# Attention on one core: where the rotary exchanges are issued, and where the last turn stands among the projections

## The chip, the cores and the metric

The program runs on one core of a Trainium2 chip. The metric is the device time of one execution in microseconds (us), taken as the median of several runs. Engines are named as the profile names them: PE is TensorE (PEld its weight loads), DVE is VectorE, ACT is ScalarE, POOL is GpSimd, SP is SyncE. ACTq and SPq are the DMA issues of ACT and SP.

## What is computed

The reference is a two-part transformer. A first block (gated linear recurrences and a retrieval layer of 16384 experts) gives x of 512 tokens by 1024. A second block of two layers follows, and the change lies in it alone. Each layer normalises 512 latent and 256 context tokens, projects them, and runs three attention branches over all 768 keys, then merges the branches with sigmoid gates, and ends in a convolutional feed-forward part:

```python
ya, ya_c = diff_attention(pl[0:3], pc[0:3], cos64, sin64, lam[l], g_diff[l], lam_init, ctx_out)
yb, yb_c = mla(pl[3:6], pc[3:6], cos_b, sin_b, g_cq[l], w_uq[l], g_ckv[l], w_ukv[l], ctx_out)
yw, yw_c = window_gqa(pl[6:9], pc[6:9], cos64, sin64, sink[l], ctx_out)
```

Queries (and in diff_attention the keys) of the 512 latent tokens are turned by axial rotary embedding: with x1, x2 the two halves of a head's rotated dimensions, the result is x1 cos - x2 sin and x2 cos + x1 sin. `ctx_out` holds in the first layer only: there the 256 context tokens are queries too. All of it is float32; most products of the kernel are made from a high and a low part of each factor (three matmuls).

## The kernel before, in words

**Stages.** Layer 0 and layer 1 each run three attentions in the order full (`mla`), differential (`diff`), window. They are called F0, D0, W0 and F1, D1, W1 here. Each has 4 groups; a group has two score maps and 6 items in layer 0 (4 blocks of 128 latent queries, 2 of context queries) or 4 items in layer 1. Channels lie on the 128 partitions, tokens along the free dimension.

**An item** goes through all engines: PE makes the scores of both maps (`scores_pe`, L3033) in PSUM; DVE takes the row minimum (`weigh_dve`, L3052, for the window L3049 with mask and sink); ACT takes the exponential and its sum (`weigh_act`, L3065); DVE and, in F and W, POOL divide by the sum (`normalise_dve` L3081 to L3092, `normalise_pool` L3100); PE transposes the weights, "the turn" (`turn_pe`, L3115), twice in F and W, where `A.turns` is 2, and once in D; ACT copies the turned weights to SBUF (`turned_act`, L3122); PE multiplies them with v (`apply_pe`, L3142). The engines run one item apart: on PE, item i's scores stand ahead of the turn of item i-1 and v's products of item i-2.

**Slots.** While group g's items run, the projections of group g+1 are made in three slots of each item. `Attention.slots` cuts each projection ("piece": q0, k0 for the latent tokens, q1, k1 for the context, v0 to v2) into units of a few matmuls, and the planner `place` deals these to the slots by cost and by a last allowed slot. All pieces of groups 1 to 3 go through one PSUM bank (`A.bank`), so a piece's first matmul waits for ACT to have copied out the piece before it (`bank_free_pe`). On PE an item is: scores, the first turn if there are two, slot 0, v's products, slot 1, the last turn, slot 2. ACT and DVE follow the same order. After a piece's last unit `piece_act` copies it to SBUF (`load_act`, L3216). In groups 1 to 3 of F, slot 1 is empty in both kernels. Group 0's pieces are made one after another ahead of the items, in seven banks.

**Rotation.** Behind the copy of q0 (and k0 in D) ACT issues DMAs that exchange the two halves of each head (`rotate_issue`, L3360: four of 32 rows in D and W, two of 16 rows in F). POOL multiplies q by the cosines in place (`rotate_pool`, L3377), DVE multiplies the exchanged copy by the sines (`rotate_dve`, L3367) and adds (L3370). `rotations_at` puts these `ROTATE_SLOTS` (2) slots behind the piece. Scores of the group wait for it ("roped"). The window's and the full attention's shared key is already turned another way: `rope_pe` (L2748) multiplies by a permutation matrix, DVE takes the sines from PSUM (`rope_dve`, L2755, L2758), POOL the cosines (`rope_pool`, L2765).

**Weights.** SP's program is one long loop: `fill_raw` waits until PE is through with the tile four places earlier and loads the next 1 MB tile (L177). ACT and DVE split it (`turn_act` L203, `turn_dve` L218) when the piece that needs it comes up.

Of the kernel before, what the change touches and what calls it, by code (L numbers as in the profile page):

```python
# [165 lines left out]
def fill_raw(k, n):  # L166
# [2610 lines left out]
ROTATE_SLOTS = 2  # L2777
# [39 lines left out]
class Attention:  # L2817
# [126 lines left out]
def attention_pe(k, A):  # L2944
# [7 lines left out]
    for i in range(n + 2):  # L2952
# [269 lines left out]
def diff_plan(k, A):  # L3222
# [56 lines left out]
def diff_piece_pe(k, A, g, p, u, of):  # L3279
# [9 lines left out]
    if w[0] == "v":  # L3289
# [14 lines left out]
def diff_piece_act(k, A, g, p):  # L3304
# [15 lines left out]
    else:  # L3320
# [236 lines left out]
def mla_turnable(A, g):  # L3557
    return (0, 3)
# [20 lines left out]
def mla_piece_pe(k, A, g, p, u, of):  # L3579
# [10 lines left out]
    if w[0] == "v":  # L3590
# [14 lines left out]
def mla_piece_act(k, A, g, p):  # L3605
# [13 lines left out]
    else:  # L3619
# [4 lines left out]
        if w == "q0":  # L3624
            rotate_issue(a, s[0], A.swap[h % 2], (64, 96), 16, f"swapped_{h % 2}", (tag, w, h),
# [1163 lines left out]
```

## Time and profile before

| | |
|---|---|
| median of three runs | 5129.85 us (5121.60, 5129.85, 5131.74) |
| the profiled execution's own time | 5121.26 us |
| its span in the trace | 5120.0 us, 1.3 us less |
| PE busy | 4837.5 us, 94% of the span |
| DVE, ACT, POOL busy | 3059.8, 1925.1, 1282.0 us |
| chain that ended last, by engine | PE 81%, DVE 8%, ACT 5%, DMA 3%, POOL 2%, issue 2% |
| the chain's steps of at least 1% that are not a weight product (L269) | L3033 3%, L3142 2%, L3115 2%, "DMA swap<-q" 1%, others |

The profile is one execution. Its first part gives the busy time of each engine; the table by stretch gives the same for chosen microseconds, with its columns being first and last us, length, then for PE, PEld, DVE, ACT and POOL the busy time and the instructions, then PEclk, the clock granted to TensorE as a share of 2.4 GHz, the DMA engines' share and GB/s; the groups by line give for each line of the kernel the busy time, the mean of one instruction in ns, and behind the bar the idle time of the engine just before them with what ended it; the timeline lists instructions in order of time, and its square brackets hold the idle time before and the releaser.

### The profile page before, as it was taken

What the parts mean: (1) busy time and instruction counts of PE and PEld (TensorE: products, weight loads), DVE (VectorE), ACT (ScalarE), POOL (GpSimd) and SP (SyncE); (2) the same over time, 40 slices, a digit from 0 to 9 for tenths busy, and PEclk for the clock granted to TensorE, in tenths of its full rate; (3) what the DMA queues carried; (4) which work ended last, traced back from release to release, by engine and by line L of the source; (5) the groups of instructions that cost most, each with busy time, mean ns of one, the idle gap of its engine ahead of it and who ended that gap; (6) DMA issues with size and microseconds to landing.
All of it is one profiled execution on the core that took longest, in us unless ns stands there. A gap on an engine that the chain in (4) does not pass through costs nothing.

```text
span 5120.0 us, 66473 instructions
## 1 busy us (share of the span) xinstructions
PE 4837.5 (94%) x27061; PEld 4091.2 (80%) x27061; DVE 3059.8 (60%) x5156; ACT 1925.1 (38%) x2868; POOL 1282.0 (25%) x1009
## 2 busy tenths in 40 slices
PE   7998989998899999999899999999999899989999
PEld 6887878788779899898678886788888678757787
DVE  4544455779947998986543535356667534444555
ACT  3444522233943333333452425232223443342332
POOL 1111000026835766662220013100000210120000
PEclk8999999999999999999899999999999899989999
DMA  4111114422468899995102110222332112203222
GB/s 162 50 51 62 34 54 161 157 92 83 182 237 307 338 345 352 342 340 189 62 15 78 40 63 30 75 78 108 114 117 92 45 56 65 73 30 103 91 91 74
DMA packets 162943, 644.38 MB, mean 126 GB/s; under 512 B 14400, under 2 KB 64592, under 8 KB 112080
## 3 DMA queue, kind: packets, MB, share of 16 engines
q1 hardware_dynamic: 112528, 467.97, 25.2%
q0 software_dynamic: 42400, 161.66, 8.5%
q10 hardware_dynamic: 7712, 10.49, 0.8%
q8 instruction: 216, 3.54, 0.3%
q14 instruction: 87, 0.71, 0.0%
HBM read 596.04 MB, written 36.70 MB: 124 GB/s over the span
## 4 chain that ended last, share of the span: by engine, by line
PE 81%; DVE 8%; ACT 5%; DMA 3%; POOL 2%; issue 2%; ACTq 1%; DVEq 0%; SPq 0%; POOLq 0%
PE banks L269 68%; PE banks L3033 3%; PE banks L3142 2%; PE banks L3115 2%; DVE oa L2275 1%; PE banks L1022 1%; ACT P L3065 1%; DMA X<-ctxT_in 1%; DMA swap<-q 1%; PE banks L395 1%; PE banks L954 1%; DVE low L218 1%; ACT high L203 1%; PE banks L1013 1%; PE banks L348 1%
## 5 line engine op out<-in xcount | busy, mean ns | idle before, releaser
L218 DVE TENSOR_TENSOR low<-raw,high 128x2048 fp32r<-128x2048 f32 (+2 forms) x333 | 730.0, 2193 | 691.5 <-ACT high L203 670.7
L269 PE MATMUL banks<-UH,high 128*128 128x512 f32 (+2 forms) x2816 | 1043.6, 371 | 32.9 <-DVE UL L510 12.3
L269 PE MATMUL banks<-UL,high 128*128 128x512 f32 (+2 forms) x2816 | 1015.0, 360 | 0.0
L269 PE MATMUL banks<-UH,low 128*128 128x512 f32 (+2 forms) x2816 | 1014.4, 360 | 0.0
L203 ACT ACTIVATE high<-raw 128x2048 fp32r<-128x2048 f32 (+3 forms) x341 | 620.0, 1819 | 689.9 <-PE banks L269 341.1
L269 PEld LDWEIGHTS banks<-UH,high 128*128 128x128 f32 (+1 forms) x2816 | 533.7, 190 | 141.8 <-issue 49.3
L269 PEld LDWEIGHTS banks<-UH,low 128*128 128x128 f32 (+1 forms) x2816 | 533.9, 190 | 88.5 <-issue 0.2
L269 PEld LDWEIGHTS banks<-UL,high 128*128 128x128 f32 (+1 forms) x2816 | 534.4, 190 | 78.0 <-issue 0.7
L269 PE MATMUL banks<-UpH,high 128*128 128x384 f32 (+1 forms) x1152 | 396.6, 344 | 5.8 <-POOL low L231 5.0
L269 PE MATMUL banks<-UpH,low 128*128 128x384 f32 (+1 forms) x1152 | 395.4, 343 | 0.0
L269 PE MATMUL banks<-UpL,high 128*128 128x384 f32 (+1 forms) x1152 | 395.3, 343 | 0.0
L269 PE MATMUL banks<-high,actH 128*128 128x512 f32 x768 | 303.9, 396 | 10.7 <-DVE actL L2510 10.7
L269 PE MATMUL banks<-low,actH 128*128 128x512 f32 x768 | 303.7, 395 | 0.0
L269 PE MATMUL banks<-high,actL 128*128 128x512 f32 x768 | 303.4, 395 | 0.0
L2475 POOL TENSOR_TENSOR ge<-ge,gt 128x384 f32<-128x384 f32 x128 | 197.2, 1541 | 345.6 <-ACT ge L2452 326.8
L4295 POOL TENSOR_TENSOR cv<-cv 128x768 f32<-128x768 f32 (+1 forms) x44 | 69.0, 1568 | 823.9 <-DVE cv L4251 823.9
L3033 PE MATMUL banks<-k,q 64*128 64x256 f32 (+4 forms) x864 | 211.1, 490 | 32.0 <-DVE q L3370 27.0
L3065 ACT ACTIVATE P<-banks,cols 128x768 f32<-128x768 f32 (+3 forms) x240 | 183.5, 769 | 131.2 <-DVE cols L3052 115.8
L269 PEld LDWEIGHTS banks<-UpH,high 128*128 128x128 f32 x1152 | 217.1, 188 | 14.3 <-issue 6.5
L3122 ACT ACTIVATE PT<-banks 128x768 f32<-128x768 f32 (+3 forms) x200 | 134.9, 674 | 235.7 <-PE banks L3115 208.1
L269 PEld LDWEIGHTS banks<-UpL,high 128*128 128x128 f32 x1152 | 217.1, 188 | 7.5
L3052 DVE TENSOR_REDUCE cols<-banks 128x1 f32<-128x768 f32 (+1 forms) x160 | 131.8, 847 | 152.0 <-PE banks L3033 151.8
(424 smaller groups left out, 9786.6 us busy)
## 6 DMA issues: line engine op xcount, KB each, us to landing
raw<-uT_in SPq DMA_DIRECT2D x64, 1024.0 KB, 6.2
raw<-ev_in SPq DMA_DIRECT2D x64, 1024.0 KB, 7.9
raw<-up_in SPq DMA_DIRECT2D x44, 1024.0 KB, 4.8
raw<-ada_in SPq DMA_DIRECT2D x40, 1024.0 KB, 4.8
gd<-stage SPq DMA_DIRECT2D x12, 2048.0 KB, 6.7
gt<-gd SPq DMA_DIRECT2D x32, 768.0 KB, 12.9
side<-ada_in SPq DMA_DIRECT2D x24, 1024.0 KB, 10.0
raw<-gate_in SPq DMA_DIRECT2D x24, 1024.0 KB, 4.8
```

Of the source, the lines that this page charges most:

```text
L203: a.e.activation(k.high[i % SPL][:, 0:w], k.raw[j % RAW][:, 0:w], ACT.Copy).then_inc(*a.inc("w_hi", j))
L218: v.e.tensor_tensor(k.low[j % RAW][:, 0:w], k.raw[j % RAW][:, 0:w], k.high[i % SPL][:, 0:w].bitcast(F32), ALU.subtract).then_inc(*v.inc("w ...
L269: ins = pe.e.matmul(out, x, y, start=start and i == 0 and j == 0, stop=stop and i == n - 1 and j == 2)
L348: ins = pe.e.matmul(s.sums[:, o:o + 1], s.sq[i % len(s.sq)][:, c * 128:(c + 1) * 128], k.ones[:, 0:1], start=(i == 0 and c == 0), stop=(j ...
L2475: g.e.tensor_tensor(s3, s3, k.gt[j % 2][:, :, (n % 2) * 2 + i, :], ALU.mult).then_inc(*g.inc("weighed", (n, i)))
L3033: ins = pe.e.matmul(k.W[1 + j][:, at:at + n], Q[lo:hi, q * 128:(q + 1) * 128], K[lo:hi, k0:k0 + n], start=True, stop=True)
L3052: v.e.tensor_reduce(nb, src, AX_X, ALU.min).then_inc(*v.inc("bias", (tag, i, j)))
L3065: a.e.activation(A.P[i % 2][j][:, 0:width], src, ACT.Exp, bias=nb, scale=-1.0, accum_out=r).then_inc(*a.inc("exp", (tag, i, j)))
L3115: ins = pe.e.transpose(k.W[3][:, x * 128:(x + 1) * 128], A.P[i % 2][j][:, x * 128:(x + 1) * 128], k.ident[:])
L3122: a.e.activation(A.turned(i, j)[:, 0:nt, :], k.W[3][:, 0:nt * 128].rearrange("p (t k) -> p t k", t=nt), ACT.Copy).then_inc(*a.inc("turned_ ...
L3142: ins = pe.e.matmul(k.B[0][lo:lo + dv, c0:c0 + 128], H.v[:, kt, v0:v0 + dv], A.turned(i, j)[:, x, :], start=(x == 0), stop=(x == len(keys) ...
L4295: g.e.tensor_tensor(va[:, 0:w], va[:, 0:w], ga[:, 0:w], ALU.mult).then_inc(*g.inc("ffn_prod", (l, j)))
```

## The change

Three things are changed in the attentions, and the planner's limits with them.

1. The exchange DMAs of groups 1 to 3 are issued by SP. `fill_raw` calls `exchange_sp` with the tile whose slot it is about to wait for, and that issues the exchanges of the groups projected from this tile, each behind a wait for the copy of q0 (or k0). ACT issues none.
2. Group 0 has no exchange: it gets new pieces "rq" (and "rk" in D), one product each with the permutation matrix, and is turned as the shared keys are. The pieces' order is q0, k0, rq, rk, k1 and so on in D; q0, k0, rq, k1 for each head in F; q0, rq, q1 in W.
3. The second run of projections (slot 1) stands behind the last turn, which follows v's products directly, on PE and ACT; DVE normalises before slot 1.
4. `ROTATE_SLOTS` is 3, and the last allowed slot of a piece that is rotated is two earlier.

```diff
@@ fill_raw
         if j >= RAW:
+            exchange_sp(k, k.plan[j - RAW][0])
             if j - RAW in k.number:
                 sp.wait_ge("mm", ("tile", k.number[j - RAW]))
@@
-ROTATE_SLOTS = 2
+ROTATE_SLOTS = 3
@@ Attention.slots
-                units += [((p, u, n), c, "act", slots + 3 if w[0] == "v" or w == "q1" else slots) for u in range(n)]
+                units += [((p, u, n), c, "act", slots + 3 if w[0] == "v" or w == "q1" else slots - 2 * (p in self.turnable(self, g)))
+                          for u in range(n)]
@@ attention_pool
-    for p in A.turnable(A, 0):
-        A.rotate_pool(k, A, 0, p)
+    for p in range(A.count(A, 0)):
+        A.first_pool(k, A, p)
@@ attention_pe
         if 2 <= i:
             apply_pe(k, A, i - 2)
-        if i < n:
-            slot_pe(k, A, i, 1)
         if 1 <= i <= n:
             turn_pe(k, A, i - 1, A.turns - 1)
         if i < n:
+            slot_pe(k, A, i, 1)
             slot_pe(k, A, i, 2)
@@ attention_act
         if 2 <= i:
             attended_act(k, A, i - 2)
-        if i < n:
-            slot_act(k, A, i, 1)
         if 1 <= i <= n:
             turned_act(k, A, i - 1, A.turns - 1)
         if i < n:
+            slot_act(k, A, i, 1)
             slot_act(k, A, i, 2)
@@ attention_dve
     for p in range(A.count(A, 0)):
         A.piece_dve(k, A, 0, p)
-    for p in A.turnable(A, 0):
-        A.rotate_dve(k, A, 0, p)
     for i in range(n):
         weigh_dve(k, A, i)
         slot_dve(k, A, i, 0)
+        normalise_dve(k, A, i)
         slot_dve(k, A, i, 1)
-        normalise_dve(k, A, i)
         slot_dve(k, A, i, 2)
@@ diff_pieces
-    return ["q0", "k0", "k1"] + (["q1"] if A.ctx_out else []) + (["v0", "v1", "v2"] if g % 2 == 0 else [])
+    return ["q0", "k0"] + (["rq", "rk"] if g == 0 else []) + ["k1"] + (["q1"] if A.ctx_out else []) + (["v0", "v1", "v2"] if g % 2 == 0 else [])
@@ diff_piece_pe
+    if w[0] == "r":
+        x = A.sets[g % 2]["qk".index(w[1])]
+        pe.wait_ge("loaded", (tag, w[1] + "0", g))
+        pe.e.matmul(bank, k.r64[:], x[:, 0:TX], start=True, stop=True).then_inc(*pe.inc("mm", ("rope", (tag, w[1], g))))
+    elif w[0] == "v":
@@ diff_piece_act (the same in mla_piece_act and window_piece_act)
-        if w[1] == "0":
-            rotate_issue(a, A.sets[g % 2][x], A.swap[x], (0, 128), 32, f"swapped_{x}", (tag, w, g),
-                         (tag, w[0], g - 1) if g else None, (tag, w[0], g))
@@ new
+def diff_exchange_sp(k, A, g):
+    tag = A.tag
+    for x, w in enumerate("qk"):
+        rotate_issue(k.sp, A.sets[g % 2][x], A.swap[x], (0, 128), 32, f"swapped_{x}", (tag, w + "0", g),
+                     (tag, w, g - 1) if g > 1 else None, (tag, w, g))
+def exchange_sp(k, tile):
+    if tile[1] == "dqk" and tile[2]:
+        diff_exchange_sp(k, k.layers[tile[0]].A[1], tile[2])
+    elif tile[1] == "uqkv":
+        for g in (2 * tile[2], 2 * tile[2] + 1):
+            if g:
+                mla_exchange_sp(k, k.layers[tile[0]].A[0], g)
+    elif tile[1] == "wq":
+        for g in (2 * tile[2], 2 * tile[2] + 1):
+            if g:
+                window_exchange_sp(k, k.layers[tile[0]].A[2], g)
```

`mla_pieces`, `window_pieces` and their piece functions are changed like those of D: "rq" is a product with `r96` or `r64`, `rope_dve` and `rope_pool` follow it, `mla_exchange_sp` and `window_exchange_sp` issue as above, and the `turnable` lists are empty for group 0.

## Rows read from the trace of the kernel before

**Rows 1.** Table by stretch: W0, F1, D1 and W1 (columns above).

```profile
3072.00:3215.00 143.00, 130.60 (x961) 97.06 (x961) 71.23 (x229) 79.30 (x214) 43.09 (x29) 0.95 0.09 27
4019.00:4140.00 121.00, 107.27 (x683) 75.32 (x685) 59.65 (x85) 62.91 (x113) 41.10 (x21) 0.94 0.06 18
4223.00:4375.00 152.00, 144.41 (x907) 118.54 (x908) 75.31 (x108) 56.38 (x92) 13.94 (x11) 0.99 0.20 64
4484.00:4612.00 128.00, 104.11 (x718) 75.25 (x717) 56.39 (x157) 61.55 (x144) 35.92 (x21) 0.88 0.11 34
```

**Rows 2.** Groups by line, stretch of W1 (4484 to 4612 us), PE.

```profile
L3033 PE MATMUL banks<-k,q 64*128 64x256 f32 (+1 forms) x128 | 24.5, 507 | 18.5 <-DVE q L3370 18.5
L3115 PE MATMUL banks<-ident,P 128*128 128x128 f32 x144 | 23.3, 291 | 4.7 <-ACT PT L3122 4.7
```

**Rows 3.** Timeline of W1, last item of its second group: start, duration, engine.

```profile
4541.91 1.14 PE L3033 MATMUL banks<-k,q 64*128 64x256 f32 x8
...
4543.72 0.59 ACT L3216 ACTIVATE q<-banks 128x512 f32<-128x512 f32 x1
...
4544.34 2.44 ACTq L3360 DMA_DIRECT2D swap<-q  x4
...
4547.68 0.74 PE L3115 MATMUL banks<-ident,P 128*128 128x128 f32 x5 [2.68 <-ACT PT L3122]
...
4548.20 0.69 DVE L3367 TENSOR_TENSOR swap<-swap,sin 128x512 f32<-128x512 f32 x1 [0.58 <-DMA swap<-q]
...
4550.91 0.81 PE L3033 MATMUL banks<-k,q 64*128 64x256 f32 x2 [2.50 <-DVE q L3370]
```

**Rows 4.** DMA issues of W1: KB each, median us from issue to landing.

```profile
swap<-q ACTq DMA_DIRECT2D x16, 64.0 KB, 2.5
```

**Rows 5.** Timeline of W1's first group.

```profile
4490.92 0.60 ACT L3216 ACTIVATE q<-banks 128x512 f32<-128x512 f32 x1 [4.26 <-PE banks L269]
...
4498.57 0.80 PE L3033 MATMUL banks<-k,q 64*128 64x256 f32 x2 [7.03 <-DVE q L3370]
```

**Rows 6.** Timeline of W0's shared key, turned by a product.

```profile
3072.54 1.02 PE L2748 MATMUL banks<-k,r 128*128 128x512 f32 x2
...
3073.59 0.70 DVE L2755 TENSOR_TENSOR banks<-banks,sin 128x512 f32<-128x512 f32 x1 [6.47 <-PE banks L2748]
...
3075.05 0.69 DVE L2758 TENSOR_TENSOR k<-k,banks 128x512 f32<-128x512 f32 x1 [0.76 <-POOL k L2765]
```

**Rows 7.** Timeline: first scores of W0, F0 and F1.

```profile
3086.55 0.81 PE L3033 MATMUL banks<-k,q 64*128 64x256 f32 x2 [3.92 <-DVE q L3370]
...
2515.72 0.67 PE L3033 MATMUL banks<-k,q 96*128 96x512 f32 x1 [1.51 <-DVE q L3370]
...
4030.84 1.19 PE L3033 MATMUL banks<-k,q 96*128 96x512 f32 x1 [3.06 <-DVE q L3370]
```

**Rows 8.** Groups by line, stretch of D1 (4223 to 4375 us), PE.

```profile
L3033 PE MATMUL banks<-k,q 64*128 64x512 f32 (+1 forms) x112 | 23.5, 508 | 4.2 <-ACT P L3065 3.4 <-ACT v L3216 0.8
```

**Rows 9.** Groups by line, stretch of W0 (3072 to 3215 us), PE.

```profile
L3115 PE MATMUL banks<-ident,P 128*128 128x128 f32 x172 | 28.4, 286 | 8.5 <-DVE P L3086 4.6 <-ACT PT L3122 3.8
```

**Rows 10.** F1: who waited for whom: total, times, longest; then its timeline.

```profile
PEld banks L269 <- ACT k L3216: 7.2, 7, 1.8
...
4041.42 0.68 DVE L3367 TENSOR_TENSOR swap<-swap,sin 32x512 f32<-32x512 f32 x1 [2.90 <-DMA swap<-q]
...
4044.69 1.82 DVE L3052 TENSOR_REDUCE cols<-banks 128x1 f32<-128x768 f32 x2
4045.47 0.87 PE L3115 MATMUL banks<-ident,P 128*128 128x128 f32 x6 [2.06 <-POOL P L3100]
```

**Rows 11.** Timeline of D1: the copy of a piece, and the next piece's first product.

```profile
4295.28 0.60 ACT L3216 ACTIVATE q<-banks 128x512 f32<-128x512 f32 x1 [3.73 <-PE banks L269]
...
4295.93 0.50 PE L269 MATMUL banks<-UH,high 128*128 128x512 f32 x1
```

**Rows 12.** Table by stretch (columns as in rows 1): W1, a group's first item.

```profile
4522.70:4530.50 7.80, 7.80 (x44) 5.75 (x44) 3.45 (x13) 2.90 (x8) 3.13 (x2) 0.61 0.00 0
```

More of the change, by code:

```diff
@@ L3334, in diff_piece_dve, with diff_first_pool @@
             lam_dve(k, A)
-    if diff_pieces(A, g)[p] == "v0":
+    w = diff_pieces(A, g)[p]
+    if w == "v0":
         turn_dve(k)
+    if w[0] == "r":
+        rope_dve(k, A, A.sets[g % 2]["qk".index(w[1])], 128, A.bank(k, g, p), (A.tag, w[1], g))
+def diff_first_pool(k, A, p):
+    w = diff_pieces(A, 0)[p]
+    if w[0] == "r":
+        rope_pool(k, A, A.sets[0]["qk".index(w[1])], 128, (A.tag, w[1], 0))
+def diff_exchange_sp(k, A, g):
[3 more added lines that the diff above has]
+                     (tag, w, g - 1) if g > 1 else None, (tag, w, g))
 def diff_rotate_dve(k, A, g, p):
@@ L3551, in mla_pieces @@
     for h in (2 * g, 2 * g + 1):
-        out += [("q0", h), ("k0", h), ("k1", h)]
+        out += [("q0", h), ("k0", h)] + ([("rq", h)] if g == 0 else []) + [("k1", h)]
     out += [("q1", h) for h in (2 * g, 2 * g + 1) if A.ctx_out]
@@ L3572, in mla_read_pe @@
     w, h = mla_pieces(A, g)[p]
-    if w[0] == "v":
+    if w == "rq":
+        pe.wait_ge("roped", (A.tag, "q", h))
+    elif w[0] == "v":
         pe.wait_ge("loaded", (A.tag, "v", g // 2, w))
@@ L3589, in mla_piece_pe @@
     bank_free_pe(k, A, g, p)
-    if w[0] == "v":
+    if w == "rq":
+        pe.wait_ge("loaded", (tag, "q0", h))
+        pe.e.matmul(bank[0:96, :], k.r96[0:96, 0:96], A.sets[g % 2][h % 2][0][0:96, 0:TX], start=True, stop=True).then_inc(
+            *pe.inc("mm", ("rope", (tag, "q", h))))
+    elif w[0] == "v":
         i = int(w[1])
@@ L3623, in mla_piece_act @@
                  -A.scale if w[0] == "q" else 1.0)
-        if w == "q0":
-            rotate_issue(a, s[0], A.swap[h % 2], (64, 96), 16, f"swapped_{h % 2}", (tag, w, h),
-                         (tag, "q", h - 2) if g else None, (tag, "q", h))
 def mla_piece_dve(k, A, g, p):
@@ L3631, in mla_piece_dve, with mla_first_pool, mla_exchange_sp @@
         turn_dve(k)
+    w, h = mla_pieces(A, g)[p]
+    if w == "rq":
+        rope_dve(k, A, A.sets[g % 2][h % 2][0], 96, A.bank(k, g, p), (A.tag, "q", h))
+def mla_first_pool(k, A, p):
+    w, h = mla_pieces(A, 0)[p]
+    if w == "rq":
+        rope_pool(k, A, A.sets[0][h % 2][0], 96, (A.tag, "q", h))
+def mla_exchange_sp(k, A, g):
+    tag = A.tag
+    for h in (2 * g, 2 * g + 1):
+        rotate_issue(k.sp, A.sets[g % 2][h % 2][0], A.swap[h % 2], (64, 96), 16, f"swapped_{h % 2}", (tag, "q0", h),
+                     (tag, "q", h - 2) if g > 1 else None, (tag, "q", h))
 def mla_rotate_dve(k, A, g, p):
@@ L3723, in window_keys_dve, with window_pieces @@
     v.wait_ge("sinks", A.l)
-def window_pieces(A):
-    return ["q0"] + (["q1"] if A.ctx_out else [])
+def window_pieces(A, g):
+    return ["q0"] + (["rq"] if g == 0 else []) + (["q1"] if A.ctx_out else [])
 def window_turnable(A, g):
-    return (0,)
+    return (0,) if g else ()
 def window_count(A, g):
-    return len(window_pieces(A))
+    return len(window_pieces(A, g))
 def window_units(A, g, p):
-    w = window_pieces(A)[p]
-    return {"q0": (8, 7), "q1": (4, 7)}[w]
+    w = window_pieces(A, g)[p]
+    return {"q0": (8, 7), "q1": (4, 7), "rq": (1, 8)}[w]
 def window_read_pe(k, A, g, p):
-    k.pe.wait_ge("loaded", (A.tag, window_pieces(A)[p], g))
+    w = window_pieces(A, g)[p]
+    if w == "rq":
+        k.pe.wait_ge("roped", (A.tag, "q", g))
+    else:
+        k.pe.wait_ge("loaded", (A.tag, w, g))
 def window_piece_pe(k, A, g, p, u, of):
     pe, tag = k.pe, A.tag
-    w, bank = window_pieces(A)[p], A.bank(k, g, p)
+    w, bank = window_pieces(A, g)[p], A.bank(k, g, p)
     if g % 2 == 0 and p == 0 and u == 0:
@@ L3753, in window_piece_pe @@
         bank_free_pe(k, A, g, p)
+    if w == "rq":
+        pe.wait_ge("loaded", (tag, "q0", g))
+        pe.e.matmul(bank, k.r64[:], A.qs[g % 2][:, 0:TX], start=True, stop=True).then_inc(*pe.inc("mm", ("rope", (tag, "q", g))))
+        return
     region = BOTH[int(w[1])]
-    last = g % 2 and p == len(window_pieces(A)) - 1
+    last = g % 2 and p == len(window_pieces(A, g)) - 1
     ins = project_part(k, bank[:, 0:region[1]], A.tile, KC, 128 * (g % 2), k.U, region, u, of)
@@ L3764, in window_piece_act @@
     a, tag = k.act, A.tag
-    w, bank = window_pieces(A)[p], A.bank(k, g, p)
+    w, bank = window_pieces(A, g)[p], A.bank(k, g, p)
     if g % 2 == 0 and p == 0:
@@ L3769, in window_piece_act @@
         a.wait_ge("mm", (tag, "s", A.last(g - 2), 1))
+    if w == "rq":
+        return
     c0, n = BOTH[int(w[1])]
     load_act(k, A, bank, n, 128, A.qs[g % 2][:, c0:c0 + n], ((tag, w, g), (tag, "q", g)), (tag, w, g))
-    if w == "q0":
-        rotate_issue(a, A.qs[g % 2], A.swap[0], (0, 128), 32, "swapped_0", (tag, w, g), (tag, "q", g - 1) if g else None, (tag, "q", g))
     if g == 0 and p == 0:
@@ L3780, in window_piece_dve, with window_first_pool, window_exchange_sp @@
         turn_dve(k)
+    if window_pieces(A, g)[p] == "rq":
+        rope_dve(k, A, A.qs[g % 2], 128, A.bank(k, g, p), (A.tag, "q", g))
+def window_first_pool(k, A, p):
+    if window_pieces(A, 0)[p] == "rq":
+        rope_pool(k, A, A.qs[0], 128, (A.tag, "q", 0))
+def window_exchange_sp(k, A, g):
+    tag = A.tag
+    rotate_issue(k.sp, A.qs[g % 2], A.swap[0], (0, 128), 32, "swapped_0", (tag, "q0", g),
+                 (tag, "q", g - 1) if g > 1 else None, (tag, "q", g))
 def window_rotate_dve(k, A, g, p):
```

23 lines of the change are left out of this document (13 added, 10 removed).

## The prediction

> **What bounds the kernel now.** I read the page first (PE is busy 94% of the span), then a table by stretch for the attentions, which alone are changed. D1 is nearly full of PE work: 144.4 of 152 us [rows 1]. F1 (107.3 of 121), W0 (130.6 of 143) and above all W1 (104.1 of 128) are not, and there the granted clock is below 1 as well: 0.88 in W1, 0.95 in W0, 0.94 in F1. A PE that waits and a half clock are what the change can win back. PE's ideal work hardly changes.
>
> Next I asked what ends PE's waits in those stretches. In W1 the scores (L3033) wait 18.5 us for DVE's last rotary step, and the turns (L3115) 4.7 us for ACT's copy of the turn before [rows 2]. Rows 3 show one such place, the last item of a group. Its scores start at 4541.91, q's copy ends at 4544.31, then ACT spends 2.44 us on four issues. ACT can copy no turned weights meanwhile, and PE's second turn waits 2.68 us. DVE gets the exchanged half at 4548.20, 3.9 us after the copy, and since the rotation stands in slot 1, ahead of `normalise_dve` in DVE's order, everything behind it is late too. The next group's scores start at 4550.91 after another 2.50 us of waiting. So of 9.0 us PE works 9.0 - 2.68 - 2.50 = 3.8.
>
> **First groups (ten products for ten exchanges).** A product with the permutation matrix takes PE 1.02 us; the sum with the sines is done at 3075.74, 3.2 us after the product's start at 3072.54 [rows 6]. There are two in each F and D, one in each W.
> - W1: q's copy ends at 4491.52, the scores start at 4498.57 [rows 5], 7.05 us later. The product can start at the copy's end, 3.2 us go by, plus 0.1 to start: gain 3.7.
> - W0: PE still has q1 to project, so the 3.2 us are hidden; the scores then wait for q1's copy only, 0.8 as D's for v [rows 8]. 3.92 [rows 7] becomes 1.02 + 0.8: gain 2.1.
> - F0 and F1: products 2 x 1.02, then 0.8 for v's copy, in place of waits of 1.51 and 3.06 [rows 7]: loss 1.3, gain 0.2. A part at half clock would add up to 2 us (the upper end).
> - D0 and D1: the stretch is full and its wait of 0.8 is v's copy, not the rotation: 2 x 2.04 lost, 4.1.
>
> Sum: -3.7 - 2.1 + 1.3 - 0.2 + 4.1 = -0.6 us.
>
> **Exchanges by SP, and three slots.** ACT loses all its issues. SP's issue has no row here; I take ACT's 0.61 each (2.44 for four), so the exchanged half still lands 3.9 us after the copy; a shorter issue would gain up to 2 us a place, and a longer one lose as much. What is queued behind SP's new waits is the weight load of four tiles on, and behind that ACT's split of it; it is delayed by at most a copy and four issues, about 3 us, and the tile is used a group or more later. That wait is hidden; uncovered it would be 3 us once a tile.
> - W1, three changes of group. Giving the planner's rule the new limits by hand, q0's last unit moves from item 2, slot 2 to item 2, slot 0, and the rotation to item 3, slot 0. The copy then comes after item 2's exponentials, some 0.6 us before item 3; landing at 3.4 us of item 3, rotated 2.6 us later (4548.20 to 4550.81 in rows 3 by the same steps, POOL's cosines between), so the next scores start at 6.1 instead of 9.0. Over PE's 3.8 us of work 2.3 us of wait stay per change. One change also has the split of a new tile, 1.9 us, ahead of the copy. Old waits: 18.5 + 4.7 - 7.0 = 16.2 [rows 2, 5]; left 3 x 2.3 + 1.9 = 8.8: gain 7.4.
> - W0: three changes whose turns wait 8.5 us [rows 9], half for DVE's normalising, which stands behind the rotation, half for ACT. With the rotation in slot 2, behind the normalising, both go; late next is the row minimum of the following item, which now stands behind the rotation. I leave 0.5 a change: gain 7.0. The bounds are 0 and 8.5.
> - F1: the rotation in slot 2 of item 0 stands ahead of the next item's row minimum: it starts at 4041.42, the minimum only at 4044.69, and the next turn has waited 2.06 us; then the next piece waits for ACT's copy of k, 7.2 us in all [rows 10]. The planner's rule now gives item 1, slot 0, behind the minimum. I take two thirds of 7.2, so 5.0; ends 0 and 9. F0 has this pattern in one group of three: 1.5. Its other waits stand behind the exponentials and stay.
> - D: PE has other work during most of it; of the 3.4 us for the exponential [rows 8] I take half, 1.7.
>
> Sum: -7.4 - 7.0 - 5.0 - 1.5 - 1.7 = -22.6 us.
>
> **The last turn ahead of slot 1.** In F slot 1 is empty, so nothing moves on PE. In W the turn loses one unit of cover, against POOL's normalising and ACT's copy of the first turn. Both are mostly done when v's products end; I take 0.8 in all. In D the turn used to stand between a piece that ends in slot 1 and one that begins in slot 2, and covered the copy between them: the copy ends at 4295.88 and the next product starts at 4295.93 [rows 11]. With the turn gone to the front, PE waits for the copy, about 0.65 us. The planner's costs are unchanged, and by its rule this happens once in D0 and four times in D1: 5 x 0.65 = 3.3. Sum +4.1 (0 to 5).
>
> **Clock.** After each change of group W1's first item runs at a granted clock of 0.61 with PE busy throughout, 7.8 us [rows 12]. By rows 1 the stretches at 1.2 GHz make 2 x 0.12 x 128 = 31 us in W1 and 2 x 0.05 x 143 = 14 in W0. Full clock would save at most half of these, 22 us; nothing would be saved if the gaps left still lower the clock. With half to two thirds of the waits gone I take a quarter, 6 us.
>
> **A rule of the skill.** At a change of group ACT's four issues take 2.44 us [rows 3], and the median issue takes 2.5 us to land [rows 4]. The Trainium skill (DMA: Bandwidth & Descriptors, Issuing engines are not separate DMA queues) says that the queues share the same engines, and that issuing from several engines saves only the issue time, usually small against the DMA. Here it is not small, so the trace does not bear out "small"; by the rule the share of SP in the sum would be near nothing, and the time the second rival's.
>
> **Sum.** -0.6 - 22.6 + 4.1 - 6 = -25 us. The profiled execution took 5121.3 us, the median of the runs is 5129.85, 8.6 more; a change in few stretches moves both alike. So 5096 for the profile, 5105 for the median.
>
> **Rivals.**
> 1. The clock holds at 2.4 GHz in the windows: another 8 to 16 us, near 5093. For it: the half clock follows the waits in W1. Against: 2 us of wait stay at each change. Chance 0.2.
> 2. The wait only moves. DVE now waits for the landing ahead of the next row minimum (W0) or ahead of the normalising (W1), and the window gains nothing at its changes. What is left is -0.6 - 5.0 - 1.5 - 1.7 + 4.1 = -5, so 5125. That the change does not do what it says is in it: SP may stand at a tile's wait when q is ready. For it: the landing takes as long as before. Against: the tile ahead is released in the group before, and q0 is ready two slots earlier in W1. Chance 0.15.
> 3. Slower. The products stand on PE's path in the first groups, each with a wait for the copy that feeds it, while PE has no gap to lose; at half clock in F and W the ten cost 10 x 2.04, with the bank's waits 4.1 more, and if the changes of group win less than these 24 us together, time is lost. At a gain of 10 from all the rest: +14, 5144. Against: 8 of the 10 follow a full stretch of products, and in W the wait they replace is 4 to 7 us. Chance 0.07.
>
> **How the numbers follow.** The forecast (gain 15 to 35) has 0.58. Runs of this kernel spread over 10 us, so about 0.2% (10 us) is what can be told from no change. Faster by more: the forecast, rival 1 and nothing of the others, 0.78. Within 0.2%: rival 2, 0.15. Slower: 0.07. The range 5086 to 5124 takes in the forecast's own 5095 to 5115, the greater part of rival 1 and the better half of rival 2; the unknown issue time (up to 2 us at six window changes, 12 us) lies within it.
>
> **What would show it.** In the profile after: no ACTq issue of swap; W1's L3033 wait for DVE near 7 us instead of 18.5, first scores 3.3 us after q's copy; W0's L3115 wait near 2; PEclk of W1 above 0.9; in D1 new waits of PE's L269 for ACT q, k and v near 0.65 each; F1's wait for k's copy near 2. It would be wrong if the issue on SP were much longer, if the rotation still set the window's scores, or if the first groups of F and D lost more than 6 us.

## The result, and the profile after

The changed kernel takes 5090.47 us (median of 4 runs, 5087.62 to 5094.91) against 5128.05 us for the kernel before (median of 4 runs): a ratio of 0.9929, 95% interval 0.9912 to 0.9946, so 37.6 us less by the medians. The forecast was 5105 with 5086 to 5124 as its range.

The profiled execution took 5094.91 us, 26.4 us less than that of before. For the kernel before it was at the lower end of the runs (5121.26 us), for the changed kernel at the upper end. The table by stretch takes out what lies outside the attentions. Its stretches are those of [rows 1], with F0 and D0 beside them, and both ends are moved with the weight tiles, so that what lies between F0 and D0, F1 and D1, D1 and W1 has the same length in both. F0 begins at 2508.33 instead of 2504: the 4.3 us were lost ahead of the attentions, in code that is the same in both kernels.

Before, the two stretches that [rows 1] leaves out, and the sum over all six (columns as there):

```profile
2504.00:2630.00 126.00, 117.38 (x808) 86.24 (x809) 63.26 (x112) 74.41 (x156) 44.05 (x26) 0.96 0.06 18
2757.00:2950.00 193.00, 189.44 (x1260) 156.58 (x1259) 102.04 (x173) 81.49 (x162) 14.97 (x11) 1.00 0.16 50
...
sum 863.00, PE 793.21 PEld 608.99 DVE 427.88 ACT 416.04 POOL 193.07; mean PE 132.20 PEld 101.50 DVE 71.31 ACT 69.34 POOL 32.18
```

After, F0, D0, W0, F1, D1, W1 in this order, and the sum:

```profile
2508.33:2631.57 123.24, 116.87 (x811) 84.83 (x810) 63.17 (x112) 74.11 (x156) 44.65 (x26) 0.97 0.06 17
2758.56:2953.61 195.05, 191.21 (x1264) 157.90 (x1263) 105.85 (x173) 81.31 (x162) 12.93 (x11) 1.00 0.14 47
3077.08:3208.32 131.24, 126.25 (x963) 93.72 (x963) 72.80 (x229) 78.86 (x214) 42.50 (x29) 1.00 0.09 27
4011.74:4124.08 112.34, 105.37 (x685) 73.55 (x687) 55.98 (x85) 63.06 (x113) 40.41 (x21) 0.97 0.06 19
4207.09:4358.21 151.12, 144.18 (x921) 118.45 (x922) 78.83 (x109) 57.68 (x93) 12.48 (x11) 1.00 0.19 61
4467.18:4585.05 117.87, 103.67 (x720) 74.93 (x720) 56.09 (x157) 61.03 (x144) 34.92 (x21) 0.91 0.11 34
sum 830.86, PE 787.54 PEld 603.39 DVE 432.73 ACT 416.06 POOL 187.88; mean PE 131.26 PEld 100.56 DVE 72.12 ACT 69.34 POOL 31.31
```

The reader is to see two things. The six stretches lost 32.1 us, nearly all in W0 (11.8), W1 (10.1) and F1 (8.7); D0 grew by 2. And the loss is of two kinds. Length less PE's busy time is what PE waited: 69.8 us before, 43.3 after, 26.5 less. PE's busy time fell by 5.7 although ten products were added. These cost, by the groups by line of the whole run after (rope products of F, of D's k and q, and of W):

```profile
L3627 PE MATMUL banks<-q,r 96*96 96x512 f32 x8 | 5.6, 796 | 0.0
L3812 PE MATMUL banks<-q,r 128*128 128x512 f32 x4 | 2.3, 644 | 0.1
L3294 PE MATMUL banks<-k,r 128*128 128x512 f32 x4 | 2.2, 640 | 0.0
L3294 PE MATMUL banks<-q,r 128*128 128x512 f32 x4 | 2.0, 592 | 0.0
```

That is 12.1 us (two records for each product), so the work that both kernels do takes 17.8 us less of PE's time. Most of this is the clock, by PEclk: W0 went from 0.95 to 1.00, F1 from 0.94 to 0.97, D1 from 0.99 to 1.00, W1 from 0.88 to 0.91. A part, 2 to 6 us, belongs to the new order of the products ("The old order" below).

What is left of the waits named in [rows 2, 5, 9], by the groups by line of PE, first in W1, then in W0:

```profile
L3116 PE MATMUL banks<-ident,P 128*128 128x128 f32 x144 | 24.7, 303 | 3.6 <-DVE P L3087 3.6
L3034 PE MATMUL banks<-k,q 64*128 64x256 f32 (+1 forms) x128 | 22.6, 473 | 9.8 <-issue 7.2 <-DVE q L2759 2.7
```

```profile
L3116 PE MATMUL banks<-ident,P 128*128 128x128 f32 x172 | 28.7, 286 | 4.0 <-POOL P L3101 3.4 <-ACT PT L3123 0.5
L3034 PE MATMUL banks<-k,q 64*128 64x256 f32 (+1 forms) x160 | 27.1, 428 | 1.0 <-ACT q L3214 0.6 <-ACT P L3066 0.3
```

(Line numbers are one higher than before.) In W1 the scores still wait 9.8 us, 2.7 of it in the first group and 7.2 at two changes of group; "issue" is put there for want of a record, and the timeline shows what it is. The first of the two changes:

```profile
4494.14 0.60 ACT L3214 ACTIVATE q<-banks 128x512 f32<-128x512 f32 x1
...
4494.76 2.41 SPq L3393 DMA_DIRECT2D swap<-q  x4
...
4498.65 0.69 DVE L3400 TENSOR_TENSOR swap<-swap,sin 128x512 f32<-128x512 f32 x1 [1.35 <-DMA swap<-q]
4498.70 1.76 POOL L3410 TENSOR_TENSOR q<-q,cos 128x512 f32<-128x512 f32 x1 [2.02 <-DMA swap<-q]
...
4500.56 0.69 DVE L3403 TENSOR_TENSOR q<-q,swap 128x512 f32<-128x512 f32 x1 [1.22 <-POOL q L3410]
...
4501.36 1.35 PE L3034 MATMUL banks<-k,q 64*128 64x256 f32 x8 [2.94 <-issue]
```

SP takes 2.41 us for four issues, as ACT did (2.44), and the exchanged half is there 3.9 us after the copy, as before. The scores start 0.1 us after DVE's last step: the rotation still ends this wait.

### The profile page after: what moved, and what is told of

It is laid out like the page before. It is cut to its first block, busy times and chain, and to the rows that moved or that the text cites. A ratio compares the mean times of both kernels' runs of the same rounds, so it can differ in the third digit from the quotient of the medians.

```text
span 5093.2 us, 66469 instructions
## 1 busy us (share of the span) xinstructions
PE 4836.6 (95%) x27081; PEld 4093.0 (80%) x27081; DVE 3065.1 (60%) x5156; ACT 1924.9 (38%) x2868; POOL 1268.1 (25%) x1009
## 4 chain that ended last, share of the span: by engine, by line
PE 83%; DVE 7%; ACT 5%; DMA 2%; issue 2%; POOL 1%; SPq 0%; DVEq 0%; ACTq 0%; POOLq 0%
PE banks L270 69%; PE banks L3034 3%; PE banks L3143 2%; PE banks L3116 2%; DVE oa L2276 1%; PE banks L1023 1%; ACT P L3066 1%; DMA X<-ctxT_in 1%; PE banks L396 1%; PE banks L955 1%; ACT high L204 1%; PE banks L1014 1%; PE banks L349 1%; DVE low L219 1%; DVE nt L521 1%
## 5 line engine op out<-in xcount | busy, mean ns | idle before, releaser
L270 PEld LDWEIGHTS banks<-UpH,low 128*128 128x128 f32 x1152 | 217.0, 188 | 5.8
## 6 DMA issues: line engine op xcount, KB each, us to landing
gt<-gd SPq DMA_DIRECT2D x32, 768.0 KB, 13.5
```

Of the source, the lines that this page charges most:

```text
L270: ins = pe.e.matmul(out, x, y, start=start and i == 0 and j == 0, stop=stop and i == n - 1 and j == 2)
```

## The experiments

Ten kernels ran, four to eleven times each, beside the kernel before. The table gives the length of the six stretches, cut as above, and the median (before: 5128 to 5130 beside every group of runs; the row of before gives the first). One profiled execution reads a stretch to about 1 us in D and W0, and less well in F and W1, where the clock varies (last section). The expectations of the first four runs give stretches whose ends were cut up to 1.3 us shorter.

| run | F0 | D0 | W0 | F1 | D1 | W1 | sum | median | ratio |
|---|---|---|---|---|---|---|---|---|---|
| before | 126.0 | 193.0 | 143.0 | 121.0 | 152.0 | 128.0 | 863.0 | 5128.05 | 1 |
| changed | 123.2 | 195.1 | 131.2 | 112.3 | 151.1 | 117.9 | 830.9 | 5090.47 | 0.9929 |
| ACT issues | 123.8 | 195.0 | 134.6 | 112.5 | 150.8 | 114.3 | 831.1 | 5090.85 | 0.9925 |
| exchange in group 0 | 122.6 | 192.6 | 134.2 | 114.0 | 148.2 | 119.7 | 831.3 | 5094.66 | 0.9933 |
| old order | 123.5 | 194.3 | 133.1 | 113.0 | 148.8 | 116.9 | 829.5 | 5092.05 | 0.9928 |
| two slots, old limits | 125.3 | 194.9 | 131.7 | 125.9 | 155.4 | 122.7 | 855.9 | 5114.81 | 0.9971 |
| three slots, old limits | 123.8 | 194.7 | 131.5 | 110.8 | 151.0 | 119.1 | 830.9 | 5092.15 | 0.9929 |
| before + slots and limits | 122.8 | 192.1 | 138.7 | 115.4 | 148.1 | 116.8 | 833.9 | 5095.83 | 0.9935 |
| before + SP issues | 126.0 | 192.4 | 146.8 | 122.0 | 151.9 | 123.8 | 862.7 | 5124.05 | 0.9992 |
| D as before | 123.3 | 192.7 | 131.2 | 112.8 | 145.8 | 116.7 | 822.5 | 5084.91 | 0.9916 |
| and W1 earlier | 123.8 | 192.9 | 131.8 | 112.9 | 145.8 | 113.1 | 820.1 | 5082.51 | 0.9909 |
| and D1 earlier | 123.8 | 192.8 | 131.0 | 112.1 | 144.8 | 113.0 | 817.5 | 5079.54 | 0.9897 |

### Each part undone alone

**ACT issues again.**

```diff
@@ fill_raw
-            exchange_sp(k, k.plan[j - RAW][0])
@@ window_piece_act (the same in diff_piece_act and mla_piece_act)
+    if w == "q0" and g:
+        rotate_issue(a, A.qs[g % 2], A.swap[0], (0, 128), 32, "swapped_0", (tag, w, g), (tag, "q", g - 1) if g > 1 else None, (tag, "q", g))
```

> The changed kernel with one part undone: the exchanges of groups 1 to 3 are issued by ACT again, right behind the copy of q0 or k0. Theory: the 2.4 us of four issues stand ahead of ACT's exponentials and copies of turned weights; the exchanged half lands as late as by SP. W1's stretch (117.9 us in the changed kernel) grows by 4 to 7, W0's (131.4) by 2 to 4, F and D by 0 to 2 each: 8 to 14 us in all, time near 0.995 of the kernel before. Rival (the issuing engine does not matter, only the landing does): no stretch grows by over 1 us, time near 0.993.

Measured: 0.9925 (0.9912 to 0.9939), the stretches 0.2 us longer in sum. Moving the issue to SP gains nothing in the whole, as the rival has it; by stages neither expectation holds, for W0 is 3.4 us longer and W1 3.6 shorter. In W0 the turns wait for ACT again, as in [rows 9]; in W1 PE waits for ACT's copies of turned weights at the three changes in place of DVE's rotation. W0's turns first, then W1's turns and scores:

```profile
L3115 PE MATMUL banks<-ident,P 128*128 128x128 f32 x172 | 29.0, 289 | 7.2 <-ACT PT L3122 6.4 <-POOL P L3100 0.8
```

```profile
L3115 PE MATMUL banks<-ident,P 128*128 128x128 f32 x144 | 24.8, 304 | 9.0 <-ACT PT L3122 8.9
L3033 PE MATMUL banks<-k,q 64*128 64x256 f32 (+1 forms) x128 | 20.0, 429 | 2.7 <-DVE q L2758 2.7
```

In W1 the wait only moved: 11.7 us by ACT's issues against 13.4 by SP's. It seems that the exchange lands and is turned while ACT issues, so that PE pays once either way; no run parts the two.

**Group 0 by exchanges.**

```diff
@@ window_pieces
-    return ["q0"] + (["rq"] if g == 0 else []) + (["q1"] if A.ctx_out else [])
+    return ["q0"] + (["q1"] if A.ctx_out else [])
@@ exchange_sp
-            if g:
-                window_exchange_sp(k, k.layers[tile[0]].A[2], g)
+            window_exchange_sp(k, k.layers[tile[0]].A[2], g)
```

(and the same in D and F, with `rotate_pool` and `rotate_dve` for group 0)

> The changed kernel with one part undone: group 0 is turned by exchanges too (by SP's queue), and the ten products are gone. Theory: W1's and W0's stretches grow by 3 to 4 and 2 us (in W1 the first scores stand 7 us behind q's copy again, 3.8 in the changed kernel), D0 and D1 shrink by 2 each, F0 and F1 by 1 and 0: the total moves by less than 3 us either way, near 0.993. Rival (the products cost more than the exchanges, since PE has no gap to lose in F and D): faster by over 5 us, near 0.992 or less. Rival on the other side (the products are where the gain is): slower by over 8 us, 0.9945 or more.

Measured: 0.9933 (0.9919 to 0.9946), 0.4 us more in the sum. The theory holds in the sum and in the signs, less well in the sizes: W0 and W1 lose 3.0 and 1.9, D0 and D1 win 2.5 and 3.0, F0 wins 0.7 and F1 loses 1.7. In W1 PE waits 3.2 us more, and the wait of [rows 5] is back:

```profile
L3036 PE MATMUL banks<-k,q 64*128 64x256 f32 (+1 forms) x128 | 21.6, 456 | 13.1 <-DVE q L3405 7.0 <-issue 6.1
```

**The old order.**

```diff
@@ attention_pe (the same in attention_act)
         if 2 <= i:
             apply_pe(k, A, i - 2)
+        if i < n:
+            slot_pe(k, A, i, 1)
         if 1 <= i <= n:
             turn_pe(k, A, i - 1, A.turns - 1)
         if i < n:
-            slot_pe(k, A, i, 1)
             slot_pe(k, A, i, 2)
@@ attention_dve
-        normalise_dve(k, A, i)
         slot_dve(k, A, i, 1)
+        normalise_dve(k, A, i)
```

> The changed kernel with one part undone: slot 1 stands ahead of the last turn again on PE and ACT, and ahead of the normalising on DVE. Theory (the order costs, in D above all, by the bank's waits between slots 1 and 2): D1's stretch (149.8) shrinks by 2.6, D0's (195.0) by 0.6, W0's and W1's by 0.4 each: 4 us faster, near 0.992. Rival (the order is what frees the window's turns, since DVE normalises ahead of a slot in which a split or a rotation may stand): W0 and W1 grow by 2 to 4 us each and the whole is 2 to 6 us slower, near 0.994.

Measured: 0.9928 (0.9914 to 0.9942), 1.3 us less in the sum, so the time cannot tell. D1 wins 2.4 us as the theory has it: PE's waits there for ACT's copies of q, k and v fall from 3.1 to 0.3. W0 loses 1.9, the rival's size, but not by the rival's mechanism: with three slots the rotation stands behind the normalising in either order, and the turns of W0 wait 1.1 us here against 4.0 in the changed kernel. All of PE's waits in W0 are 2.8 us against 5.0; what is longer is its busy time, 130.3 against 126.3. The table by stretch of W0 in the old order, then UH,high, one of the three products of high and low parts that make a weight product, in the old and in the new order:

```profile
3076.87:3209.98 133.11, 130.33 (x963) 96.75 (x963) 72.74 (x229) 79.08 (x214) 42.52 (x29) 0.99 0.08 27
```

```profile
L270 PE MATMUL banks<-UH,high 128*128 128x256 f32 (+1 forms) x95 | 38.2, 403 | 0.0
```

```profile
L270 PE MATMUL banks<-UH,high 128*128 128x256 f32 (+1 forms) x95 | 35.5, 373 | 0.0
```

The other two products differ by only 0.3 us each (32.4 against 32.1 and 32.2), so 2.4 of these 2.7 us are not the clock. A run of weight products begins with UH,high, and in the old order the turn parts the products of an item into two runs. Over all six stretches the old order has 6.9 us less of waits and 5.6 more of busy time: the new order trades one for the other.

**Two slots and the old limits; then three slots and the old limits.**

```diff
-ROTATE_SLOTS = 3
+ROTATE_SLOTS = 2
@@ Attention.slots
-                units += [((p, u, n), c, "act", slots + 3 if w[0] == "v" or w == "q1" else slots - 2 * (p in self.turnable(self, g)))
+                units += [((p, u, n), c, "act", slots + 3 if w[0] == "v" or w == "q1" else slots)
```

(the second kernel has the second hunk alone)

> The changed kernel with one part undone: ROTATE_SLOTS is 2 and the last allowed slot of a rotated piece is the old one. Theory (the place of the rotation sets the window's scores and F1's copies): W1 grows by 7 us, W0 by 2 to 4, F1 by 5, F0 by 1, D by 1 in all: 16 to 18 us slower than the changed kernel, near 0.9965. Rival (SP's issues alone already free the place, and the later slot only shifts the wait): less than 4 us in all, near 0.9935.

> The changed kernel with the old last allowed slots, ROTATE_SLOTS still 3. It parts the 26 us that both together gave. Theory (F1's and D's share is the place of the rotation alone, since the planner puts their pieces alike under both limits; W1's share is the limit): F1's stretch stays within 1.5 us of 112.3 and D1's of 151.1, W1's grows from 117.9 to 122 to 126; time 5 us above the changed kernel, near 0.994. Rival (the limit is what matters everywhere): F1 goes back towards 125, the time to 0.997.

Measured: 0.9971 (0.9961 to 0.9981), 25.0 us more in the sum, with the first; 0.9929 (0.9916 to 0.9943) and the changed kernel's sum with the second. One constant, `ROTATE_SLOTS`, carries the gain. The first theory was too small (25 us, not 16 to 18); the second held in F1 and D1 and failed in W1 (119.1, not 122 to 126) and in the time. The places of the gain are F1 (13.5 to 15 us), D1 (4.3) and F0 (2.1). The limit moves units of W1 alone, and in W1 these two kernels have the same order on every engine. So in F1 the only difference is that DVE's rotation stands behind the next item's row minimum instead of ahead of it, and POOL's behind one more normalising. The timeline of F1, two slots:

```profile
4035.45 0.68 DVE L3400 TENSOR_TENSOR swap<-swap,sin 32x512 f32<-32x512 f32 x1 [2.84 <-DMA swap<-q]
4035.50 1.77 POOL L3410 TENSOR_TENSOR q<-q,cos 96x512 f32<-96x512 f32 x1 [9.80 <-DMA swap<-q]
...
4037.26 2.20 POOL L3101 TENSOR_SCALAR P<-P,cols 128x768 f32<-128x768 f32 x1
...
4038.73 1.82 DVE L3053 TENSOR_REDUCE cols<-banks 128x1 f32<-128x768 f32 x2
...
4039.51 0.87 PE L3116 MATMUL banks<-ident,P 128*128 128x128 f32 x6 [2.06 <-POOL P L3101]
...
4044.58 4.47 PE L3034 MATMUL banks<-k,q 96*128 96x512 f32 x8
```

and of the changed kernel, three slots:

```profile
4029.57 2.20 POOL L3101 TENSOR_SCALAR P<-P,cols 128x768 f32<-128x768 f32 x1 [6.99 <-DVE cols L3084]
...
4032.06 0.96 DVE L3053 TENSOR_REDUCE cols<-banks 128x1 f32<-128x768 f32 x1 [2.59 <-PE banks L3034]
4032.36 1.26 POOL L3410 TENSOR_TENSOR q<-q,cos 96x512 f32<-96x512 f32 x1 [0.59 <-DMA swap<-q]
...
4034.34 0.68 DVE L3400 TENSOR_TENSOR swap<-swap,sin 32x512 f32<-32x512 f32 x1
4034.96 0.85 PE L3116 MATMUL banks<-ident,P 128*128 128x128 f32 x6 [0.64 <-ACT PT L3123]
...
4038.36 2.74 PE L3034 MATMUL banks<-k,q 96*128 96x512 f32 x8
```

With two slots POOL waits for the landing and turns q before it normalises, and PE's turn waits 2.06 us for that; DVE takes the minimum only after the rotation. Then the next item's eight score products, the same work, take 4.47 us instead of 2.74. That is the second part of the gain. The table by stretch for the 15 us from the start of these scores on, two slots and then three:

```profile
4044.58:4059.58 15.00, 14.82 (x97) 9.94 (x96) 7.68 (x12) 7.57 (x15) 3.98 (x3) 0.88 0.15 40
```

```profile
4038.36:4053.36 15.00, 14.81 (x103) 10.26 (x102) 8.64 (x13) 7.95 (x15) 6.45 (x4) 1.00 0.14 40
```

PE is busy for 14.8 us in both, at a granted clock of 0.88 in one and 1.00 in the other, and works through 97 matmuls and 103. For F1 as a whole, two slots and then three (with the old limits):

```profile
4014.87:4140.72 125.85, 112.89 (x685) 77.44 (x687) 57.80 (x85) 63.35 (x113) 41.73 (x21) 0.91 0.06 17
```

```profile
4010.44:4121.28 110.84, 104.07 (x685) 72.95 (x686) 55.98 (x85) 62.64 (x113) 40.46 (x21) 0.99 0.06 19
```

Of the 15.0 us, 6.2 are waits (12.96 to 6.77) and 8.8 are the clock (112.89 to 104.07 for the same 685 matmuls in the same order, 0.91 to 0.99). This is what two slots cost in the changed kernel; F1 of the kernel before (121.0 at 0.94) was better off than this F1 with two slots.

### Parts put into the kernel before

```diff
-ROTATE_SLOTS = 2
+ROTATE_SLOTS = 3
@@ Attention.slots
-                units += [((p, u, n), c, "act", slots + 3 if w[0] == "v" or w == "q1" else slots) for u in range(n)]
+                units += [((p, u, n), c, "act", slots + 3 if w[0] == "v" or w == "q1" else slots - 2 * (p in self.turnable(self, g)))
+                          for u in range(n)]
```

> The kernel before with ROTATE_SLOTS 3 and the earlier last allowed slots alone. Theory (the place of the rotation in the order of DVE is the gain; taken back from the changed kernel it cost 26 us of stretches, F1 13.5, W1 4.8, D1 4.3, F0 2.1): alone it gives 18 to 26 us, near 0.996, and F1's stretch falls from 121 to near 110. Rival (it works only together with the order in which DVE normalises ahead of slot 1): less than 12 us, 0.998 or more.

Measured: 0.9935 (0.9921 to 0.9948), 29.1 us of stretches, more than the theory's upper end, though F1 came to 115.4 and not to 110:

```profile
4018.19:4133.62 115.43, 106.84 (x685) 75.08 (x687) 56.05 (x85) 62.67 (x113) 41.27 (x21) 0.95 0.06 19
```

Against [rows 1] F1 won 5.6 us here, 5.1 of it waits (13.7 to 8.6) and hardly any clock. Without the other parts, the constant and the limits give nine tenths of the change's 32.1. W0 is where it falls short most, at 138.7 against 131.2: without the other parts its first scores still wait for the exchange, and the turns for ACT's copies behind its issues.

The other kernel is the one before with every exchange issued by SP, group 0's too (`exchange_sp` as in the change, with no condition on g).

> The kernel before with all its exchanges, group 0's too, issued by SP and nothing else changed. Theory (only the landing counts, the issuing engine does not): within 4 us of the kernel before, 0.9992 to 1.0008, W1's stretch within 3 us of 128. Rival (ACT's issues ahead of its copies of turned weights cost the old order what the new places hide): W1 and W0 together 6 to 12 us shorter, near 0.998.

Measured: 0.9992 (0.9983 to 1.0001), 0.3 us of stretches. In the sum the theory holds; W1 is 4.2 us shorter, a little beyond its bound, and W0 3.8 longer. There is the second rival of the prediction, a wait that only moves. PE's turns in W0 waited 4.6 us for DVE and 3.8 for ACT [rows 9]; now they wait for DVE alone, whose normalising stands behind the rotation, and no less:

```profile
L3119 PE MATMUL banks<-ident,P 128*128 128x128 f32 x172 | 28.6, 287 | 9.3 <-DVE P L3090 9.2
```

So in W0 the parts need each other. SP frees the turns of ACT, and that shows only once DVE's normalising stands ahead of the rotation, by the slots or by the new order, either of which does (131.7 with two slots in the new order).

### Three steps further

First D gets back the exchange in group 0 (as in the run above that has it everywhere) and the old order:

```diff
@@ attention_pe (the same in attention_act)
+        if i < n and A.turns == 1:
+            slot_pe(k, A, i, 1)
         if 1 <= i <= n:
             turn_pe(k, A, i - 1, A.turns - 1)
         if i < n:
-            slot_pe(k, A, i, 1)
+            if A.turns == 2:
+                slot_pe(k, A, i, 1)
             slot_pe(k, A, i, 2)
```

> The changed kernel, but the differential attentions keep the exchange in group 0 (by SP) and the old order of the last turn on PE and ACT. Theory (in D both parts cost and nothing is gained): D1's stretch (151.1) loses the four waits of 0.69 and its two products, 5 us, D0's (195.05) 2.5 to 3: 7 us less than the changed kernel, near 0.9915. Rival (the two parts hide one another, or D's gaps move): under 3 us less, near 0.9925.

Measured: 0.9916 (0.9903 to 0.993), 8.4 us of stretches, D1 5.3 and D0 2.3. In D both parts were a loss. D1's weight products waited for ACT's copies of k, q and v in the changed kernel (first), and hardly do here (the group of v has no wait left):

```profile
L270 PE MATMUL banks<-UH,high 128*128 128x512 f32 (+1 forms) x101 | 38.7, 383 | 3.2 <-DVE X L3963 1.5 <-ACT k L3214 1.0 <-ACT q L3214 0.7
L270 PE MATMUL banks<-high,UH 128*128 128x256 f32 x96 | 27.4, 285 | 1.4 <-ACT v L3214 1.4
```

```profile
L270 PE MATMUL banks<-UH,high 128*128 128x512 f32 (+1 forms) x101 | 38.5, 382 | 2.0 <-DVE X L3973 1.5 <-ACT k L3224 0.5
```

Then the last allowed slot of q0 in W1, and after that of q0 and k0 in D1, is one earlier (2 becomes 3 in layer 1; F1's pieces get the same limit, and the planner deals them as before).

> As the run before, and in W1 the last allowed slot of q0 is one earlier still (it ends in item 1, slot 2, and is turned in item 2, slot 2). Theory (W1's scores wait 2.9 and 4.2 us for a rotation that stands in the last item's slot 0; turned an item ahead it is hidden): W1's stretch (117.9) shrinks by another 5 to 8 us, near 0.990. Rival (with no projection left for the last two items PE has no cover there and ACT's exponentials set their pace): W1 within 2 us of 117.9 or longer, no faster than the run before.

> As the run with the early W1, and in D1 the last allowed slot of q0 and k0 is one earlier too: in groups 1 and 3 k0 ends in item 1, slot 2 and is turned in item 2, slot 2. Theory (D1's scores wait twice 1.24 us for DVE's last step on k, which stands in the last item): D1's stretch (145.75 in that run) loses 2 to 2.5 us, near 0.9905. Rival (the wait was harmless or comes back at the bank between k0 and k1, now in adjacent slots): within 1 us.

Measured: 0.9909 (0.9894 to 0.9924) with W1 3.6 us shorter, and 0.9897 (0.9882 to 0.9912) with D1 1.0 shorter again. By time neither step is told apart from the run ahead of it; the three together are 11 us below the changed kernel by the medians (5079.54), and 13.4 by the stretches. In W1 the scores' waits for the rotation at the changes of group are gone:

```profile
L3039 PE MATMUL banks<-k,q 64*128 64x256 f32 (+1 forms) x128 | 26.4, 452 | 4.7 <-DVE q L2759 2.7 <-ACT P L3071 2.1
L3121 PE MATMUL banks<-ident,P 128*128 128x128 f32 x144 | 23.7, 293 | 1.9 <-POOL P L3106 1.8
```

All PE's waits in W1 are 7.3 us instead of 13.4 in the run ahead, but only 3.6 came out of the length: the theory's 5 to 8 was too much, as PE's busy time rose by 2.4. A length of W1 is not read better than 3.6 us (last section), so it is the waits that show this step. In D1 the scores' 2.5 us of waiting for DVE's k are gone as well, and 1.0 of them came out.

## Why the prediction was right, and where not

The sign, the range and the order of size held, and so did the mechanism behind most of the sum: PE's waits for a rotation or for what stands behind it, and the half clock after them. The parts of the sum held less well, and a match of totals hides that.

- **First groups, -0.6.** Right in the sum (-0.4), by misses of about 1 us that cancel, which is luck. Against the exchange, D0 and D1 lost 2.5 and 3.0 (2.04 each in the sum), W0 and W1 won 3.0 and 1.9 (2.1 and 3.7). F0 lost 0.7 and F1 won 1.7 (1.3 lost and 0.2 won). In W1 the first scores start 3.8 us behind q's copy, not 3.3.
- **The last turn ahead of slot 1, +4.1.** Undoing it gave 1.3. D's part was right: four waits near 0.65 were named for D1, and four of 0.69 are there (D1 of the kernel before had two of 1.4 for k, which the text did not see and which are gone). The failed step is W, where the turn was to lose 0.8 of cover and nothing else was to move. It lost more, for PE's waits are 2.2 us longer in W0 and 1.4 in W1 than with the order undone; but PE's busy time in W0 is 4.1 shorter, which the text had at nothing, and W0 gained 1.9.
- **Exchanges by SP, and three slots, -22.6.** The amount was about right and the cause that the text led with was wrong. It said that ACT's 2.44 us of issues [rows 3] hold up PE; SP's issues alone gave 0.3 us, and taking them out of the change cost 0.2. The place of the rotation on DVE and POOL is nearly the whole of it in F1, D1 and W1. W0 is different: there undoing the slots costs nothing (131.7 against 131.2), the slots put into the kernel before give 4.3, SP alone gives nothing. The 11.8 takes SP's issues together with the slots or the new order, and the product of the first group (3.0). F1 was taken at 5.0 with an end at 9. For the kernel before that was right (5.6, of which 5.1 waits); in the changed kernel the same constant decides over 15.0, of which 6.2 are waits. W1 was near in its waits (8.8 left at the changes, measured 7.2 and 3.6, 10.8) but wrong on the planner's limits: they took the waits from 16.9 to 14.2 us and the length from 119.1 to 117.9.
- **The clock, -6.** This is the term that was mis-sized. PE's unchanged work takes 17.8 us less. With the order undone PE's busy time is 5.6 longer, 2.4 of it not the clock by the rows of UH,high, so 12 to 15 us is an estimate of the clock's part. Where the order was the same throughout (the slots put into the kernel before), PE's busy time fell by 9.6, from 793.2 to 783.7. The text took a quarter of the time at half clock in W0 and W1 and nothing in F. W0 won all of its half clock, and F1's clock rose too; that it falls behind waits of 2 us is what the run with two slots shows.

Without the clock the prediction's sum is -19.1. With 12 to 15 us for the clock, 17 to 20 of the measured 32.1 are left for all other terms. So these were about right in their sum, and the clock makes nearly all of the 7 us between -25 and -32.1. By the medians the gain is 37.6. The run's own profiles do not reach that: in each run here the medians show 3 to 8 us more than the stretches do, which fits a profiled execution of before that lies 7 to 9 us under its medians. The text expected both to move alike.

**The signs.** ACT issues no exchange any more, PEclk of W1 is 0.91, and the four waits of D1 are there. W1's scores wait 9.8 us where 7 were named, and W0's turns 4.0 where 2 were named, mostly for POOL. F1's wait for k's copy was to fall from 7.2 [rows 10] to near 2 and fell to 4.4.

**The rivals.** The result lies at the price of the first (near 5093), and its mechanism is half true: the half clock went from W0 wholly and from W1 hardly (0.88 to 0.91). The second, the wait that moves, is what W1 shows when ACT issues, and W0 when SP alone issues; it did not decide. The third, the loss by the products, stands only in D, where products and bank's waits together cost 7.7 us.

**The rule of the skill.** The prediction set the page on DMA of the Trainium skill (DMA: Bandwidth & Descriptors, Issuing engines are not separate DMA queues) against the 2.44 us of issue, and sided with the row. By time the rule was right: 0.9925 with ACT's issues, 0.9929 with SP's. The row was real too, but an issue of 2.4 us that another engine needs for as long is not 2.4 us of the path.

## What to carry to other kernels

Where engines run a written order, look first at what stands behind a step that waits for a transfer, and move that step behind whatever is already due; one constant did here what moving the DMA issues to another engine did not. Price a removed PE wait twice: the wait itself, and the half clock behind it, read from the table by stretch. Compare stretches of the same work in the same order for that, since PE's busy time also moves with the order. And give each stage its own order, since what helps a stage with gaps (the window) is a loss in a full one (D).

## What was not expected of the hardware

**The clock alone moves a stretch by 3.6 us.** The kernels with two and three slots and the old limits run W1 with the same order on every engine. PE's scores wait 16.1 us in both, all its waits are 16.9 us, yet the stretches differ:

```profile
4488.16:4610.84 122.68, 105.76 (x720) 76.35 (x719) 58.52 (x157) 60.99 (x144) 35.31 (x21) 0.89 0.11 33
```

```profile
4464.28:4583.35 119.07, 102.20 (x720) 73.91 (x719) 59.57 (x157) 61.04 (x144) 35.24 (x21) 0.93 0.11 34
```

Where the granted clock is below 1 as here, one execution may not read a stretch better than this. So W1's difference between ACT's and SP's issues (3.6) is left open.

**A one-column instruction of DVE took 1.15 us instead of 0.16.** In the run with the earlier W1, DVE's and POOL's steps fall together:

```profile
4488.62 1.27 POOL L3420 TENSOR_TENSOR q<-q,cos 128x512 f32<-128x512 f32 x1 [3.12 <-DMA swap<-q]
4488.76 1.15 DVE L3087 TENSOR_TENSOR cols<-cols 128x1 f32<-128x1 f32 x1
...
4490.21 2.24 POOL L3106 TENSOR_SCALAR P<-P,cols 128x640 f32<-128x640 f32 x1 [0.32 <-DVE cols L3089]
4490.73 1.17 DVE L3413 TENSOR_TENSOR q<-q,swap 128x512 f32<-128x512 f32 x1
```

DVE's step on one column (two inputs), which takes 0.16 us elsewhere, ends when POOL's ends, and the addition beside POOL's normalising takes 1.17 instead of 0.69. The Trainium skill (SBUF — State Buffer, Who interferes with whom) says that a DVE instruction with two inputs in SBUF contends with a GpSimd instruction that reads SBUF, and calls the shared ports an exclusive lock. The first pair of rows agrees. The second agrees that they contend, but not with a lock for a whole instruction: DVE's addition ends 0.55 us ahead of POOL's normalising, and both are slowed (POOL's takes 2.24 us, against a mean of 1.88 for this shape in the run ahead). It may be a part of what the earlier W1 gave back; that was not tried.
